# Moving the first sum of squares behind the first output tile, with separate buffers, and the memory's sum into a score bank, in a two-layer hybrid decoder kernel

### What does this kernel compute?

```python
def rms_norm(x, g):
    x32 = x.astype(F32)
    y = x32 * lax.rsqrt(jnp.mean(x32 * x32, axis=-1, keepdims=True) + EPS)
    return (y * g.astype(F32)).astype(x.dtype)

def hybrid_layer(x, mem, ln_g, mem_ln_g, qk_g, w_in, b_forget, w_mem_kv,
                 w_br_sb, w_br_fox, w_br_dil, w_br_mem, w_out):
    h = rms_norm(x, ln_g)
    u = jnp.einsum('bsd,de->bse', h, w_in)
    ...
    o_dl = dilated_mixture(rope(rms_norm(heads(q_dl, N_HEADS_DIL), qk_g[2])),
                           rope(rms_norm(heads(k_dl, N_HEADS_DIL), qk_g[3])),
                           heads(v_dl, N_HEADS_DIL)).reshape(B, S, W_DIL)
    mkv = jnp.einsum('bmd,de->bme', rms_norm(mem, mem_ln_g), w_mem_kv)
    ...
    return x + jnp.einsum('bsd,de->bse', merged, w_out)
```

### Which lines change?

The first group now has 17 units instead of 14: x_sum is the third and stands after the eighth step (the first tile is then complete), and all memory units come at earlier steps (squares after step 23 instead of 28, the rest after 34 instead of 42, mem_sum after 46 instead of 55). This holds for both layers. In the first layer the eight squares get a buffer each, so that ScalarE's squares no longer wait for VectorE's sums; GpSimd adds two of the eight squares to a third, ahead of its third weight item, and VectorE makes five sums instead of seven, two of them ahead of the last low part of x, behind a wait for GpSimd's two. mem_sum is written to a score bank instead of T.

```diff
@@ -41,6 +41,7 @@
 P_SLOTS = 3
 ROOM_AT_END = 4
 ROOM = 5
+FIRST_ADDS = (2, 4, 1, 6, 7)
 CONST_LOADS = 4 + 2 * DEPTH
 
 F32 = mybir.dt.float32
@@ -257,7 +258,7 @@
         return [new(kind, MM if kind[0] == "m" else DIL, i) for kind, i in names]
 
     dense(named(("q", 0), ("k", 0), ("q", 2), ("k", 2), ("q", 4), ("k", 4), ("q", 1), ("k", 1)),
-          [room(), [("x_sum",)]] + [room()] * 4 + [[("mem_square",)]] + [room()] * 2 + [[("mem_rest",)]] + [room()] * 2 + [[("mem_sum",)]] + [room()], lag=2)
+          [room()] * 2 + [[("x_sum",)]] + [room()] * 3 + [[("mem_square",)]] + [room()] * 2 + [[("mem_rest",)]] + [room()] * 2 + [[("mem_sum",)]] + [room()] * 4, lag=2)
     dense(named(("v", 0), ("q", 3), ("k", 3), ("v", 2), ("q", 5), ("k", 5), ("v", 4)),
           [room()] * 2 + [unit for c in range(4) for unit in
                           ([("mem_high", c)] + ([("mem_low", c - 1)] if c else []), room())] + [[("mem_low", 3)], room()], lag=2)
@@ -424,6 +425,8 @@
         normed_of = [normed[:, :], o_norm[:, :]]
         turned_of = [turned[:, :], inv_den[:, :]]
         acc = [inv_den, o_norm]
+        first_square_place = [turned[:, :], sig[:, 0, :], sig[:, 1, :], normed[:, :], o_norm[:, :], inv_den[:, :],
+                              square[:, 0, :], square[:, 1, :]]
         turned_probs = [inv_den[:, :], v_dil[:, KT * S:(KT + 1) * S]]
         row_den = forget_col
         gated = [probs[:, i, :] for i in range(2)]
@@ -449,6 +452,7 @@
         first_h_hi = sem("first_h_hi")
         first_h_lo = sem("first_h_lo")
         first_summed = sem("first_summed")
+        first_odd_summed = sem("first_odd_summed")
         x_last = sem("x_last")
         out_stored = sem("out_stored")
         mem_in = sem("mem_in")
@@ -620,7 +624,7 @@
                 turn_users.append((("max", DIL, 0), max_kept, DIL))
                 out_users[2].append((("max", DIL, 1), max_ready, DIL))
             elif s[0] == "mem_sum":
-                turn_users.append(("mem_sum", mem_rstd, "ln"))
+                score_users.append((s, mem_rstd, "ln"))
             elif s[0] == "row":
                 (out_users[s[2] % 2] if in_out_bank(s) else score_users).append((s, row_max, s[1:]))
             elif s[0] == "col":
@@ -886,13 +890,13 @@
                         if l:
                             pe.wait_ge(*x_summed.of(KT - 1, ago=1))
                         else:
-                            pe.wait_ge(first_summed, KT - 1)
+                            pe.wait_ge(first_summed, len(FIRST_ADDS))
                         mm(T[:, :], ones, turned[:, :], start=True, stop=True).then_inc(x_total.sem, 1)
                     elif kind == "mem_sum":
-                        wait(pe, turn_ring.before("mem_sum"))
+                        wait(pe, score_ring.before(s))
                         pe.wait_ge(*mem_added.of(3))
                         for i in range(2):
-                            last = mm(T[:, 0:MEM], ones, sig[:, 0, i * MEM:(i + 1) * MEM], start=i == 0, stop=i == 1)
+                            last = mm(R[score_ring.slot(s)][:, 0:MEM], ones, sig[:, 0, i * MEM:(i + 1) * MEM], start=i == 0, stop=i == 1)
                         last.then_inc(mem_total.sem, 1)
                     elif kind == "mm":
                         t, half, i = s[1:]
@@ -1160,9 +1164,7 @@
                 act.activation(h_hi[:, kt, :], xT[:, kt, :], ACT.Copy, scale=ln_all[:, kt:kt + 1]).then_inc(first_h_hi, 1)
 
             def first_square(kt):
-                if kt >= 3:
-                    act.wait_ge(first_summed, kt - 2)
-                act.activation(x_square_place(kt), xT[:, kt, :], ACT.Square).then_inc(first_squares, 1)
+                act.activation(first_square_place[kt], xT[:, kt, :], ACT.Square).then_inc(first_squares, 1)
 
             act.preload_act_table_set("natural_log_exp_and_others")
             first_split(0)
@@ -1171,13 +1173,15 @@
             first_high(1)
             first_square(0)
             first_high(2)
+            first_square(1)
             first_split(1)
-            for kt in range(3, KT):
-                first_square(kt - 2)
+            for kt in range(3, KT - 1):
                 first_high(kt)
+                first_square(kt - 1)
+            first_square(KT - 2)
+            first_high(KT - 1)
+            first_square(KT - 1)
             first_split(2)
-            first_square(KT - 2)
-            first_square(KT - 1)
             act.wait_ge(setup, 2)
             for l in range(DEPTH):
                 Signal.now = l
@@ -1218,7 +1222,7 @@
                             act.activation(mem_square_place(c), memT[:, c, :], ACT.Square).then_inc(mem_squared.sem, 1)
                     elif kind == "mem_sum":
                         act.wait_ge(*mem_total.of(0))
-                        act.activation(mem_rstd_row[:, :], T[:, 0:MEM], ACT.Ln, scale=1.0 / D, bias=eps).then_inc(mem_rstd.sem, 1)
+                        act.activation(mem_rstd_row[:, :], R[score_ring.slot(s)][:, 0:MEM], ACT.Ln, scale=1.0 / D, bias=eps).then_inc(mem_rstd.sem, 1)
                         act.wait_ge(*mem_rstd.of("ln"))
                         act.activation(mem_rstd_row[:, :], mem_rstd_row[:, :], ACT.Exp, scale=-0.5).then_inc(mem_rstd.sem, 1)
                     elif kind == "x_sum":
@@ -1372,16 +1376,20 @@
 
             def first_add(kt):
                 dve.wait_ge(first_squares, kt + 1)
-                if kt >= 2:
-                    dve.wait_ge(first_summed, kt - 1)
-                dve.tensor_tensor(turned[:, :], turned[:, :], x_square_place(kt), ALU.add).then_inc(first_summed, 1)
+                n = FIRST_ADDS.index(kt)
+                if n:
+                    dve.wait_ge(first_summed, n)
+                dve.tensor_tensor(turned[:, :], turned[:, :], first_square_place[kt], ALU.add).then_inc(first_summed, 1)
 
             dve.wait_ge(params_in, 16 * DEPTH)
             for kt in range(KT):
+                if kt == KT - 1:
+                    dve.wait_ge(first_odd_summed, 2)
+                    first_add(1)
+                    first_add(KT - 2)
                 first_low(kt)
-                if kt >= 3:
-                    first_add(kt - 2)
-            first_add(KT - 2)
+                if kt in (3, 5):
+                    first_add(kt - 1)
             first_add(KT - 1)
 
             def h_low(kt, layer):
@@ -1731,6 +1739,13 @@
                                    f(w_hi[:, g % SPLIT_SLOTS, c]), ALU.subtract).then_inc(w_lo_ready, 1)
 
             for g in range(EARLY):
+                if g == EARLY - 1:
+                    for n, kt in enumerate((3, 5)):
+                        pool.wait_ge(first_squares, kt + 1)
+                        if n:
+                            pool.wait_ge(first_odd_summed, n)
+                        pool.tensor_tensor(first_square_place[1], first_square_place[1], first_square_place[kt], ALU.add)\
+                            .then_inc(first_odd_summed, 1)
                 low(g)
             for l in range(DEPTH):
                 Signal.now = l
```

### What does the profiler show before the change?

The page is one execution under the profiler, slowest core; times in us unless marked ns, Lnnn a source line. Parts: engine busy times, 40 slices in busy tenths (PEclk is TensorE's granted clock), DMA queues, the critical chain, the costliest instruction groups (busy, mean ns, idle before and its releaser), DMA issues.

```text
span 1243.9 us, 18059 instructions
## 1 busy us (share of the span) xinstructions
PE 1215.8 (98%) x6260; PEld 985.1 (79%) x6260; DVE 631.7 (51%) x1115; ACT 674.5 (54%) x1285; POOL 694.0 (56%) x565
## 2 busy tenths in 40 slices
PE   5999999999999999999998999999999999999998
PEld 4778888777888888888887888887778888888887
DVE  5789633777744322223338985348776442222231
ACT  5666444677554544544456654457765555444541
POOL 3767432475443576776457755236734446777662
PEclk8999999999999999999999999999999999999999
DMA  7444331222222344444355444222222224444442
GB/s 216 115 104 126 95 72 48 63 74 68 60 69 68 85 107 118 102 112 114 102 153 144 119 112 110 51 60 57 72 60 69 69 60 106 111 103 114 109 119 102
DMA packets 209458, 118.72 MB, mean 95 GB/s; under 512 B 9688, under 2 KB 200536, under 8 KB 209368
## 3 DMA queue, kind: packets, MB, share of 16 engines
q1 hardware_dynamic: 209368, 117.56, 36.3%
HBM read 107.04 MB, written 4.19 MB: 89 GB/s over the span
## 4 chain that ended last, share of the span: by engine, by line
PE 89%; DVE 5%; ACT 2%; issue 1%; POOL 1%; DMA 0%; SPq 0%; DVEq 0%; ACTq 0%; POOLq 0%
PE dense L833 74%; PE score L833 6%; PE out L833 3%; PE acc L833 3%; PE acc L1086 1%; PE turn L833 1%; DVE o_norm L1515 1%; DVE turned L1532 1%; DVE og_dil_lo L1523 1%; POOL dk_lo L1800 1%; DVE turned L1529 1%; POOL w_lo L1730 0%; PE turn L937 0%; ACT w_hi L1201 0%; ACT dq_hi L1272 0%
## 5 line engine op out<-in xcount | busy, mean ns | idle before, releaser
L1730 POOL TENSOR_TENSOR w_lo<-w_raw,w_hi 128x512 fp32r<-128x512 f32 (+1 forms) x400 | 503.6, 1266 | 512.5 <-ACT w_hi L1201 457.6
L833 PE MATMUL dense<-h_hi,w_hi 128*128 128x512 f32 x1168 | 472.6, 405 | 7.6 <-DVE h_lo L1370 6.7
L833 PE MATMUL dense<-h_lo,w_hi 128*128 128x512 f32 x1168 | 457.7, 392 | 0.0
L833 PE MATMUL dense<-h_hi,w_lo 128*128 128x512 f32 x1152 | 451.0, 392 | 0.0
L833 PEld LDWEIGHTS dense<-h_hi,w_hi 128*128 128x128 f32 x1168 | 221.1, 189 | 64.0 <-issue 9.9
L1201 ACT ACTIVATE w_hi<-w_raw 128x512 fp32r<-128x512 f32 (+1 forms) x401 | 231.7, 585 | 68.8 <-PE dense L833 68.4
L833 PEld LDWEIGHTS dense<-h_hi,w_lo 128*128 128x128 f32 x1152 | 217.5, 189 | 47.0
L833 PEld LDWEIGHTS dense<-h_lo,w_hi 128*128 128x128 f32 x1168 | 221.2, 189 | 41.6 <-issue 0.8
L1457 DVE TENSOR_TENSOR sig<-dense,x_rstd_row 128x512 f32<-128x512 f32 x48 | 33.2, 692 | 212.9 <-issue 126.5
L1246 ACT ACTIVATE sig<-sig 128x512 f32<-128x512 f32 x48 | 30.4, 633 | 126.8 <-DVE sig L1457 126.8
L1459 DVE TENSOR_TENSOR raw<-dense,x_rstd_row 128x512 f32<-128x512 f32 x80 | 54.9, 687 | 38.0 <-PE dense L833 19.5
(11 more groups left out here) (268 smaller groups left out, 2004.6 us busy)
## 6 DMA issues: line engine op xcount, KB each, us to landing
w_raw<-in_w_in SPq DMA_DIRECT2D x292, 256.0 KB, 2.9
w_raw<-in_w_out SPq DMA_DIRECT2D x32, 256.0 KB, 2.8
v_dil<-in_x SPq DMA_DIRECT2D x16, 256.0 KB, 3.3
w_raw<-in_w_mem_kv SPq DMA_DIRECT2D x16, 256.0 KB, 3.0
turned<-normed SPq DMA_DIRECT2D x48, 64.0 KB, 2.4
inv_den<-o_norm SPq DMA_DIRECT2D x48, 64.0 KB, 2.5
silu_z<-in_mem SPq DMA_DIRECT2D x4, 512.0 KB
w_raw<-in_w_br_dil SPq DMA_DIRECT2D x16, 128.0 KB, 2.4
```

Of the source, the lines that this page charges most:

```text
L833: return nc.tensor.matmul(o, lhsT, rhs, start=start, stop=stop, skip_group_check=True)
L1730: pool.tensor_tensor(w_lo[:, g % SPLIT_SLOTS, c], w_raw[:, g % RAW_SLOTS, c], f(w_hi[:, g % SPLIT_SLOTS, c]), ALU.subtract).then_inc(w_lo_ ...
```

### How fast was the old version?

| | before |
|---|---|
| median of 3 runs | 1246.86 us (1245.73 to 1246.88) |
| profiled execution, its own time | 1245.78 us |
| its span | 1243.9 us |
| TensorE matmuls (PE) | 1215.8 us busy, 98% |
| TensorE weight loads (PEld) | 985.1 us, 79% |
| VectorE (DVE) | 631.7 us, 51% |
| ScalarE (ACT) | 674.5 us, 54% |
| GpSimd (POOL) | 694.0 us, 56% |
| mean granted TensorE clock | 0.993 |

### What did the forecast say?

The prediction took TensorE to bound the kernel where the change acts. It added 11.6 us for mem_sum and 4 to 4.5 us at the start, about 16 us, took off 2.5 us, and forecast 1233.4 us, range 1229 to 1239.

### Faster or slower?

About level: a run takes 0.32% less time than it did.

| | before | after |
|---|---|---|
| median | 1246.38 us (7 runs, 1244.91 to 1247.63) | 1242.37 us (7 runs, 1241.62 to 1242.87) |
| span of the profiled execution | 1243.9 us | 1240.4 us |
| mean granted TensorE clock | 0.993 | 0.996 |

The ratio is 0.9968, with a 95% interval from 0.9959 to 0.9977: the changed kernel is 4.0 us (0.3%) faster. The prediction was 13 us.

A forecast was written before the change was run, and what follows sets the result against it.

The forecast's parts named there:

- mem_sum no longer waits: Once in each layer: in a score bank mem_sum waits for nothing, gaining 5.8 us a layer, 11.6 us together.
- The start: TensorE's idle gap before x_sum: steps six to eight run inside it, x_sum starts at 18.5 to 19, gaining 4 to 4.5 us.
- What is given back: Behind mem_sum: without TensorE's wait VectorE cannot catch up, so next tiles may wait for a dense bank; 2.5 us taken off.
- The strongest case on the other side: VectorE and GpSimd set the pace, dense-bank waits return, GpSimd's sums delay the start: about 1250 us; slower given 0.02.

### Why was the prediction wrong?

The prediction was 1233.4 us; the kernel took 1242.37, 4.0 us less than before instead of 13. The main cause is one thing in two places: VectorE and GpSimd draw each other's operations out. The change gave GpSimd work at the start beside VectorE's, and in the rope stage, where the tiles with rotary position factors are made, it took away a pause of TensorE that had hidden VectorE's lag. At the start the sharing of the sums took the whole gain, 2.3 us of it shown to be this; in the rope stage it took over half, 5.9 of 10.9 us, where a VectorE operation of 0.68 us lasted 1.78 us beside GpSimd.

1. **mem_sum no longer waits: right.** The prediction said that mem_sum's place in bank T cost 5.8 us a layer, the 3.8 us wait for ScalarE to read the bank and the low clock behind it, 11.6 us in both. TensorE's wait is gone, and the head sums (the matmuls that sum a head's squares) that were 12.23 us apart are 5.89 us apart. mem_sum itself takes 0.91 us (6.80 less 5.89), not 0.5, so the gain at that place is 5.4 us a layer, 10.9 in both. (The prediction also set the memory's squares nine steps earlier; that is mem_sum's shift, theirs is five.)

2. **The start: wrong, and this is the first step that failed.** The prediction set the last low part of x at 17.5 us, x_sum at 18.5 to 19 and a gain of 4 to 4.5 us. Measured were 20.67 and 22.51, and the first head sum came 0.27 us later than before, less than executions of one start differ by. With the start undone and the memory half kept, the kernel took 1241.47 us, no more than with the whole change. The prediction kept GpSimd's sums as something that VectorE waits for, and put at nothing what they do to the length of VectorE's own operations, 0.75 us before. In the changed kernel GpSimd's two sums of squares and then its weights' low parts run beside them, and the last three low parts take 1.45 to 1.76 us. Three runs tell the cause. With those two sums cut to 64 of 512 columns and nothing else changed, the low parts took 0.74 us, x_sum started at 19.16 and the kernel took 1240.11 us, 2.3 us less. With VectorE's last low part ahead of the sums and GpSimd's sums left, x_sum started at 22.72 and the kernel took 1243.23 us. With all seven sums on VectorE, five operations on VectorE having become seven, x_sum started at 18.63, where the prediction had set it for the shared sums, the clock was 1.00 from 13 to 26 us and the kernel took 1236.19 us. So the start as designed, the sum behind the first tile with a buffer for each square, is worth about 5 us (5.3 between 1241.47 and 1236.19; the first head sum at 27.77 instead of 33.51), and sharing the sums with GpSimd cost all of it. Of the 6.2 us by which that kernel beats the changed one, the length of GpSimd's sums is shown to account for 2.3 us by the medians (3.87 us at the first head sum of the profiled execution, the fastest of its four). The rest stands with the sums' place ahead of GpSimd's weights, VectorE's wait for them and the clock, and was not taken apart.

3. **What is given back: the mechanism was right, the size was not.** The prediction said that TensorE's pause let VectorE catch up, and took off 2.5 us. Measured were 5.9 us in the two stages with mem_sum (2.96 and 2.92) and 1.3 us more behind them, where further rope tiles come, 7.1 in all. VectorE reads a tile every 6.77 us, busy for 6.72 of 6.80, where TensorE makes one every 5.89; after some four tiles TensorE waits, for a dense bank (where its tiles are summed), for a head sum's squares and for a weight. The stretching was in the trace before, 1.78 us for a norm that takes 0.75 us alone, and had been read there as a lag to be caught up and not as a pace. With GpSimd's product with the rope's cosines cut to 64 of 512 columns VectorE's low part of a tile's squares took 0.68 us instead of 1.78, a tile was read every 5.75 us, the stage took 53.96 us instead of 56.9, and the kernel 1231.27 us. The 59.38 us before less the 5.43 us that mem_sum's place had cost come to 53.95: nothing is given back there then.

4. **The bank and the earlier memory sums.** With mem_sum put into a score bank alone, all else as before, the kernel took 1243.46 us; with the memory's squares and sums at earlier steps too, 1241.47. In the stage, by the profiled executions, the bank is worth 1.5 to 1.6 us a layer net and the earlier steps 0.9: that GpSimd's three sums of the memory's squares then fall less into the time in which VectorE is behind is the likely reason, and was not tried by itself.

The sum of the parts is the result: +0.3 at the start, -10.9 for mem_sum, +5.9 given back in its two stages and +1.3 behind them make -3.5 us, the difference of the two profiled spans (1243.9 and 1240.4).

The strongest case on the other side, in which VectorE and GpSimd set the pace, had been priced at 1250 us. That is what happened, in part; its waits did not take all of the gain.

A page bears on this. The Trainium skill, "SBUF — State Buffer", section "SBUF: two separate sides", says that VectorE and GpSimd share a port pair which one of them holds for a whole instruction, and that a VectorE operation with two SBUF inputs contends for it with a GpSimd operation that reads SBUF. The trace agrees in the pattern: operations with two SBUF inputs went from 0.75 to 1.76 us, and VectorE's reads of a dense bank in PSUM stayed at 0.69 us beside a busy GpSimd. By that rule one operation of each, one behind the other, would take the sum of their lengths alone, 1.97 us (0.68 and 1.29); the trace has about 1.70 us, and the measurement decides. The Trainium skill, "Perfetto Trace Analysis", section "Optimizing Scalar/DVE Operations", warns that moving work between these two engines might not help; here moving two sums cost 6.2 us (1242.37 against 1236.19).

What stays open: how much of the start's 5 us is the sums' earlier end and how much the clock that no longer fell. The start also differs by about 1 us between executions: kernels with one and the same start had their first head sum at 33.51, 32.90 and 32.54 us.

### What carries over to other kernels?

An engine that is half idle by its busy share is not free if it slows its neighbour: before moving work from VectorE to GpSimd, cost both engines' operations at the length that they have in the trace while the other one works. When a wait of the bounding engine is taken away, compare the period of every engine that feeds it in that stage with its own: if one is longer (here 6.77 us a tile against 5.89), the gain lasts only until the buffers between them are full. An operation narrowed in place, with all orders and waits kept, tells a costly neighbour from a bad order.

### What did the runs show of the hardware?

- The stretching is mutual. While both were busy, VectorE's operation took about 1.78 us (0.68 alone) and GpSimd's 1.75 (1.29 alone). In the changed kernel one of each went by in about 1.70 us (VectorE's starts at 47.73 and 49.44, GpSimd's at 47.23 and 48.93), less than the 1.97 us of the two one after the other:

```profile
47.23 1.74 POOL L1738 TENSOR_TENSOR w_lo<-w_raw,w_hi 128x512 fp32r<-128x512 f32 x1
...
47.73 1.78 DVE L1546 TENSOR_TENSOR dq_lo<-turned,dq_hi 128x512 fp32r<-128x512 f32 x1
...
48.93 1.73 POOL L1775 TENSOR_TENSOR sig<-sig 128x512 f32<-128x512 f32 x1
...
49.44 1.78 DVE L1523 SCALAR_TENSOR_TENSOR normed<-raw,small,square 128x512 f32<-128x512 f32 x1
```

- TensorE's clock did not fall where its waits were shorter, and that is part of what the cheaper start gave. With all sums on VectorE TensorE's waits from 14 us on were 0.30, 0.29 and 1.41 us, and the clock stayed at 1.00 (2.4 GHz) from 13 to 26 us; in the changed kernel they were 0.67, 1.31 and 2.30 us, the clock was 0.50 (1.2 GHz) from 21 to 26 us, and x_sum took 2.04 us instead of 1.10.
